# The end of a second output projection: when a stored tile is fetched back, and which of two tiles is normalised first

## The chip, the cores and the metric

The kernel runs on one core of a Trainium2 chip. The metric is the device time of one execution in microseconds (us); less is better. PE is the matrix engine (PEld its weight loads), DVE the vector engine, ACT the scalar engine, POOL the GpSimd engine, SP the engine that here issues the transfers.

## The reference, cut to what matters

Two hybrid layers are followed by a second block. Each layer ends in an output projection with a gate, a scaled residual and a layer norm; the second block begins with an RMS norm and a wide projection of the result.

```python
def hybrid_layer(x, cond, ...):              # DEPTH = 2 layers
    ...
    y = jnp.concatenate([y_a, y_b], axis=-1) @ w_out
    return layer_norm(ALPHA * x + gate[:, None, :] * y, ln_g, ln_b)

def second_block(x, p, norm_pre, w_in, ...):
    B, S, _ = x.shape
    ...
        h = rms_norm(x, norm_pre[i])
        (aq, ak, av, az, dq, dk, dv, db, da, dz, gate_att, gate_dn) = split_cols(h @ w_in[i])
        ...
```

x is 1024 rows of 1024 columns in float32; a tile is 128 rows, so there are eight tiles, 0 to 7.

## The kernel before

`stage_first_output` runs once for each layer. The second run (layer 1) is given an object `ahead` of class `InputsAhead`, which does the first steps of the next stage, `stage_attention_inputs`, inside this one. Only that run is touched.

**The projection.** Float32 products are made of three passes of a rounded type: every operand is split in a high part (a copy on ACT) and a low part (a subtraction on POOL or DVE). The tiles are worked on in the order 1, 2, 3, 0, 4, 5, 6, 7 (`ORDER`); a *position* is a place in that order, so that tile 0 stands at position 3 and tiles 4 to 7 at positions 4 to 7. For one position PE runs 48 matmuls (L1650) over `ys` (`oys`, the split input, L1691 on ACT and L1719 on POOL) into two of eight PSUM banks.

**DVE's step for position n** is the loop at L1747: the gate times the PSUM sum (L1758), plus ALPHA times the residual row `oxb` (L1762), statistics (L1763 to L1766, after which `s_mv` counts up), and then the two closing operations of position n-1 (L1771, L1773), after which `s_o` counts up and SP stores that tile (L1621). POOL's loop makes the factor 1/sqrt(var + eps) of each position with two tiny operations (L1728, L1730), which L1773 waits for. The three buffers `ozb` take turns.

**What `ahead` adds.** Tile 1 and tile 0 of the stored sum are fetched back (L309; tile 1 into `fx`, tile 0 into the staging buffer `ostg` number 2), their squares are summed on ACT (`square`, L329, shown as ACTIVATE and ACTIVATION_READ_ACCUMULATOR), POOL makes a factor of each (`rstd`, L335 and L337 on `frs_ahead`), DVE multiplies the tile by it (`normalise`, L341), PE transposes tile 0 (`turn`, L161), and ACT scales the transposed tile (`scale`, L352 and L356). Eight slices of the next weight matrix are fetched by `load_w` (L314) and split by ACT (`w_hi`, L318) and POOL (`w_lo`, L322) through four places of 256 KB in `ostg` 0 and 1: slices 4 to 7 can be fetched only when `w_lo` has emptied a place.

**What sets the order.** Each engine runs its instructions in the order in which they are written; a wait for a semaphore holds all that stands behind it on that engine. In the loops of the four engines the `ahead` calls stand between the steps of given positions:

- SP, step n: load of the next residual row, store of position n-1 after `s_o`, then after that store at n = 3 the fetch of tile 1, the norm weights and slices 0 to 3; at n = 5 the fetch of tile 0, which waits until tile 0's own store has landed (`wait_stored(0)`); at n = 5 and 6 slices 4, 5 and 6, 7.
- ACT: `w_hi` of slices 0 to 3 behind the input copy of position 6; behind that of position 7 the squares of tiles 0 and 1, then `w_hi` of slices 4 to 7, then `scale`.
- POOL, step n: low part of the input of position n+3, factor of position n, at n = 3 to 6 two `w_lo`, then at n = 5 and 6 the factor of tile 0 and of tile 1.
- DVE: `normalise` of tile 0 ahead of the step of position 6, of tile 1 ahead of that of position 7.

All engines meet at a barrier (L116 to L118) before the next stage begins; nothing of the next stage is issued ahead of it.

Of the kernel before, what the change touches and what calls it, by code (L numbers as in the profile page):

```python
# [26 lines left out]
NT = SEQ // P  # L27
# [193 lines left out]
class FirstTile:  # L221
# [32 lines left out]
    def rstd(self, pool):  # L254
        pool.memset(self.power[:, :], -0.5).then_inc(self.s_pow, 1)
        pool.wait_ge(self.s_mv, 1)
        pool.tensor_scalar(self.rs[:, :], self.mv[:, 1:2], LN_EPS, None, ALU.add).then_inc(self.s_pow, 1)
        pool.wait_ge(self.s_pow, 2)
        pool.tensor_tensor(self.rs[:, :], self.rs[:, :], self.power[:, :], ALU.pow).then_inc(self.s_rstd, 1)
# [7 lines left out]
    def turn(self, pe):  # L267
        pe.wait_ge(self.s_xn, 1)
        turn_tile(pe, self.k, 0, self.x, KC).then_inc(self.s_xT, 1)
# [10 lines left out]
class InputsAhead:  # L280
# [43 lines left out]

    def square(self, act, n):
        act.wait_ge(self.s_x[n], 16)
        if n:
            act.wait_ge(self.s_sx, n)
        act.activation(self.hf[:, :], self.x[n][:, :], ACT.Square, accum_out=self.ss[:, n:n + 1]).then_inc(self.s_sx, 1)  # L329

    def rstd(self, pool, n):
        if n == 0:
            pool.memset(self.power[:, :], -0.5).then_inc(self.s_pow, 1)
        pool.wait_ge(self.s_sx, n + 1)
        pool.tensor_scalar(self.rs[:, n:n + 1], self.ss[:, n:n + 1], 1.0 / D, EPS, ALU.mult, ALU.add).then_inc(self.s_pow, 1)  # L335
        pool.wait_ge(self.s_pow, n + 2)
        pool.tensor_tensor(self.rs[:, n:n + 1], self.rs[:, n:n + 1], self.power[:, :], ALU.pow).then_inc(self.s_rx, 1)  # L337

    def normalise(self, dve, n):
        dve.wait_ge(self.s_rx, n + 1)  # L340
        dve.tensor_scalar(self.x[n][:, :], self.x[n][:, :], self.rs[:, n:n + 1], None, ALU.mult).then_inc(self.s_xn, 1)  # L341

    def turn(self, pe):
        pe.wait_ge(self.s_xn, 1)
        turn_tile(pe, self.k, 0, self.x[0], KC).then_inc(self.s_xT, 1)

    def scale(self, act):
# [1196 lines left out]
def stage_first_output(k, l, x_in, x_out, first, ahead, block, begun):  # L1544
    nc, t, ps = k.nc, k.t, k.ps
    with ExitStack() as ctx:
# [32 lines left out]
        @block.sync  # L1579
        def _(sp):  # L1580
            def load_y(n):
                if n >= LEAD + YF:
                    sp.wait_ge(s_ylo, n - YF + 1)
                m = ORDER[n]
                sp.dma_start(yf[n % YF][:, :, :], t["yTd"][:, :, m * P:(m + 1) * P]).then_inc(s_yl[n % YF], 16)

            sp.wait_ge(begun.s_pv, begun.values)
            for kc in range(begun.EARLY_W, KC):
                if kc >= STAGING:
                    sp.wait_ge(s_wlo, kc - STAGING + 1)  # L1590
                begun.load_w(sp, (kc,))
                if kc == STAGING:
                    for i in range(2):
                        sp.wait_ge(begun.s_bst[i], 16 * begun.stores)
                        sp.wait_ge(begun.s_ast[i], 16 * begun.stores)
                    load_y(LEAD)
                    load_y(LEAD + 1)
            sp.dma_start(gb[:, 0, :], t["ln_g"][l:l + 1, :].to_broadcast([P, D])).then_inc(s_gb, 16)
            sp.dma_start(gb[:, 1, :], t["ln_b"][l:l + 1, :].to_broadcast([P, D])).then_inc(s_gb, 16)
            def load_x(n):  # L1600
                m = ORDER[n]
                sp.dma_start(xb[n % 2][:, :], x_in[m * P:(m + 1) * P, :]).then_inc(s_x[n % 2], 16)

            def wait_stored(tile):
                p = ORDER.index(tile)
                sp.wait_ge(s_st[p % 3], 16 * (p // 3 + 1))

            load_x(0)
            for n in range(NT + 1):
                if n:  # L1610
                    sp.wait_ge(s_mv, n)
                if 1 < n < NT - LEAD:
                    load_y(n + LEAD)
                if n + 1 < NT:
                    load_x(n + 1)
                if ahead and n == NT:
                    ahead.store_h(sp)
                if n:
                    sp.wait_ge(s_o, n)
                    m = ORDER[n - 1]  # L1620
                    sp.dma_start(x_out[m * P:(m + 1) * P, :], zb[(n - 1) % 3][:, :]).then_inc(s_st[(n - 1) % 3], 16)  # L1621
                if first and n == 3:
                    first.load_w(sp)
                if first and n == 5:
                    wait_stored(0)
                    first.load_x(sp, x_out)
                if ahead and n == 3:
                    wait_stored(1)
                    sp.wait_ge(s_wlo, KC)
                    ahead.load_x(sp, 1)  # L1630
                    ahead.load_npre(sp)
                    for v in range(4):
                        ahead.load_w(sp, v)
                if ahead and n == 5:
                    wait_stored(0)
                    ahead.load_x(sp, 0)
                if ahead and n in (5, 6):
                    ahead.load_w(sp, 2 * n - 6)
                    ahead.load_w(sp, 2 * n - 5)
            for i in range(3):  # L1640
                sp.wait_ge(s_st[i], 16 * len(range(i, NT, 3)))
            if ahead:
                sp.wait_ge(ahead.s_st, 16)
# [34 lines left out]
        @block.scalar  # L1678
        def _(act):
            def y_hi(n):  # L1680
                if n < LEAD:
                    act.wait_ge(begun.s_yl[n], 16)
                else:
                    act.wait_ge(s_yl[n % YF], 16 * (len(range(LEAD + (n - LEAD) % YF, n + 1, YF))))
                if n == 1:
                    act.wait_ge(begun.s_pv, begun.values)
                if n == LEAD:
                    act.wait_ge(s_ylo, LEAD)
                if n >= YS:
                    act.wait_ge(s_mm, n - YS + 1)  # L1690
                act.activation(ys[n % YS][:, 0], (begun.yf[n] if n < LEAD else yf[n % YF])[:, :, :], ACT.Copy).then_inc(s_yhi, 1)  # L1691

            act.wait_ge(begun.s_qk, begun.scores)
            for kc in range(KC):
                if kc < LEAD:
                    y_hi(kc)
                act.wait_ge(s_wl[kc % STAGING], 16 * (kc // STAGING + 1))
                act.activation(w[:, 0, kc, :], stg[kc % STAGING][:, :], ACT.Copy).then_inc(s_whi, 1)
            for n in range(LEAD, NT):
                y_hi(n)  # L1700
                if ahead and n == NT - 2:
                    for v in range(4):
                        ahead.w_hi(act, v)
            if first:
                first.modulate(act)
            if ahead:
                ahead.square(act, 0)
                ahead.square(act, 1)
                for v in range(4, KC):
                    ahead.w_hi(act, v)  # L1710
                ahead.scale(act)

        @block.gpsimd
        def _(pool):
            pool.memset(power[:, :], -0.5).then_inc(s_pow, 1)

            def y_lo(n):
                pool.wait_ge(s_yhi, n + 1)
                pool.tensor_tensor(ys[n % YS][:, 1], (begun.yf[n] if n < LEAD else yf[n % YF])[:, :, :],  # L1719
                                   ys[n % YS][:, 0].bitcast(F32), ALU.subtract).then_inc(s_ylo, 1)  # L1720

            for n in range(LEAD):
                y_lo(n)
            for n in range(NT):
                if n + LEAD < NT:
                    y_lo(n + LEAD)
                pool.wait_ge(s_mv, n + 1)
                pool.tensor_scalar(rstd[:, n:n + 1], mv[:, n, 1:2], LN_EPS, None, ALU.add).then_inc(s_pow, 1)  # L1728
                pool.wait_ge(s_pow, n + 2)
                pool.tensor_tensor(rstd[:, n:n + 1], rstd[:, n:n + 1], power[:, :], ALU.pow).then_inc(s_rstd, 1)  # L1730
                if first and n == 6:
                    first.rstd(pool)
                if ahead and 3 <= n < 7:
                    ahead.w_lo(pool, 2 * n - 6)
                    ahead.w_lo(pool, 2 * n - 5)
                if ahead and 5 <= n < 7:
                    ahead.rstd(pool, n - 5)

        @block.vector
        def _(dve):  # L1740
# [5 lines left out]
            for n in range(NT + 1):  # L1746
                if first and n == 7:  # L1747
                    first.stats(dve)
                if first and n == 8:
                    first.normalise(dve)  # L1750
                if ahead and 6 <= n < NT:
                    ahead.normalise(dve, n - 6)
                if n < NT:
                    z = zb[n % 3]
                    if n >= 3:
# [2631 lines left out]
```

## Time and profile before

| what | value |
|---|---|
| median of 3 runs | 3461.86 us (3453.28 to 3467.61) |
| the profiled execution | 3461.83 us |
| its span, first to last instruction | 3460.0 us |
| PE busy in the span | 3073.5 us (89%) |
| DVE, ACT, POOL busy | 2075.8, 1384.6, 1145.8 us |

The profile is one execution. Times of its rows count from the start of the span; the execution is 1.83 us longer than the span. The stretch that the change touches lies between 1316 and 1380 us.

### The profile page before, as it was taken

To read this page: it belongs to the slowest core of one execution; us is meant where nothing else is said; L and a number is where in the kernel's file an instruction comes from. 1 tells how busy PE (TensorE), PEld (TensorE's weight loads), DVE (VectorE), ACT (ScalarE), POOL (GpSimd) and SP (SyncE) were. 2 spreads that over 40 slices of the span, in tenths; PEclk is the share of its full clock that TensorE was granted. 3 is DMA by queue.
4 is the path that set the end of the run, shared out by engine and by line. 5 is a ranking of instruction groups with operands and counts; after the bars stand their busy time and mean duration, and the time that the engine had idled before them with its cause. 6 is when DMAs were issued, how large, how long until landed. Compare 5 with 4: busy or idle time off the path is not lost. (4 is left out here: it accounts for less than half of the span.)

```text
span 3460.0 us, 44468 instructions
## 1 busy us (share of the span) xinstructions
PE 3073.5 (89%) x16273; PEld 2512.4 (73%) x16273; DVE 2075.8 (60%) x3903; ACT 1384.6 (40%) x2740; POOL 1145.8 (33%) x1250
## 2 busy tenths in 40 slices
PE   5899989978998996889999998878879787899988
PEld 3578866846786675778888886778767787788777
DVE  6689976666997746767761015478755786111323
ACT  1266466124664641336652213454324543121222
POOL 2236422321562314421014332244422443424320
PEclk9999999999999998999999999999989999999999
DMA  6322334521333244300002123133131421413421
GB/s 216 116 74 89 104 110 131 175 100 38 89 92 131 89 134 148 103 25 1 1 28 86 49 84 98 39 81 82 48 104 38 92 71 53 155 49 110 140 88 43
DMA packets 227147, 303.15 MB, mean 88 GB/s; under 512 B 40911, under 2 KB 142031, under 8 KB 224753
## 3 DMA queue, kind: packets, MB, share of 16 engines
q1 hardware_dynamic: 215410, 279.33, 26.7%
q10 hardware_dynamic: 11520, 20.98, 1.7%
q8 instruction: 130, 2.13, 0.3%
q14 instruction: 87, 0.71, 0.1%
HBM read 241.91 MB, written 58.33 MB: 87 GB/s over the span
## 5 line engine op out<-in xcount | busy, mean ns | idle before, releaser
L815 PE MATMUL psum<-qs,hT 128*128 128x512 f32 x1344 | 309.3, 392 | 6.2 <-POOL qs L900 6.2
L815 PEld LDWEIGHTS psum<-qs,hT 128*128 128x128 f32 x1344 | 254.0, 189 | 61.5 <-issue 5.4
L2432 PE MATMUL psum<-bhsn,bringn 128*128 128x512 f32 x1152 | 265.0, 392 | 14.4 <-POOL bringn L2488 13.6
L2787 PE MATMUL psum<-hTs,cws 128*128 128x512 f32 x1056 | 262.2, 410 | 17.0 <-POOL hTs L3080 15.2
L2432 PEld LDWEIGHTS psum<-bhsn,bringn 128*128 128x128 f32 x1152 | 217.9, 189 | 61.5 <-issue 14.0
L2787 PEld LDWEIGHTS psum<-hTs,cws 128*128 128x128 f32 x1056 | 209.5, 200 | 62.4 <-POOL hTs L3080 15.6
L2432 PE MATMUL psum<-bhsa,bringa 128*128 128x512 f32 x1056 | 241.7, 391 | 2.7 <-POOL bringa L2488 2.7
L2432 PEld LDWEIGHTS psum<-bhsa,bringa 128*128 128x128 f32 x1056 | 199.3, 189 | 44.7 <-issue 3.1
L980 DVE TENSOR_SCALAR_CACHE_REDUCE junk<-score,cand 128x384 uint8<-128x384 f32 x248 | 186.8, 809 | 2.2
L1650 PE MATMUL psum<-w_out,oys 128*128 128x512 f32 x768 | 180.8, 397 | 6.2 <-DVE w_out L1744 4.6
L1650 PEld LDWEIGHTS psum<-w_out,oys 128*128 128x128 f32 x768 | 146.5, 192 | 41.0 <-issue 5.8
L862 ACT ACTIVATE sign<-key,wbias 128x896 bf16<-128x896 f32 x124 | 134.5, 1085 | 47.0 <-POOL wbias L906 37.1
L1937 PE MATMUL psum<-fw,fhs 128*128 128x512 f32 x576 | 141.2, 405 | 10.4 <-POOL fw L1893 10.4
L1937 PEld LDWEIGHTS psum<-fw,fhs 128*128 128x128 f32 x576 | 110.4, 194 | 38.0 <-POOL fw L1893 12.9
L3139 DVE SCALAR_TENSOR_TENSOR cacc<-craw,taps,cacc 128x1024 f32<-128x1024 f32 x96 | 132.6, 1381 | 3.4
L900 POOL TENSOR_TENSOR qs<-stg,qs 128x512 fp32r<-128x512 f32 x80 | 111.5, 1407 | 37.6 <-ACT qs L836 34.1
L1316 ACT ACTIVATE pm<-pm,nm 128x384 f32<-128x384 f32 (+7 forms) x128 | 99.2, 775 | 47.9 <-DVE nm L1428 47.1
L2266 DVE TENSOR_REDUCE amx<-psum 128x1 f32<-128x1024 f32 x64 | 78.3, 1224 | 64.3 <-PE psum L2136 64.3
L1226 PE MATMUL psum<-ks,qs 128*128 128x512 f32 (+3 forms) x384 | 106.3, 388 | 11.4 <-DVE mx L1425 11.3
L1425 DVE CUSTOM_DVE_ANT_0 pm<-psum,score 128x384 f32<-128x384 f32 (+5 forms) x96 | 85.0, 886 | 46.9 <-PE psum L1226 38.0
L2488 POOL TENSOR_TENSOR bringn<-bstgn,bringn 128x512 fp32r<-128x512 f32 x48 | 62.9, 1315 | 146.3 <-ACT bringn L2459 146.3
L2488 POOL TENSOR_TENSOR bringa<-bstga,bringa 128x512 fp32r<-128x512 f32 x47 | 63.7, 1359 | 143.4 <-ACT bringa L2459 143.4
(524 smaller groups left out, 7048.6 us busy)
## 6 DMA issues: line engine op xcount, KB each, us to landing
stg<-in_w_in SPq DMA_DIRECT2D x96, 256.0 KB, 2.7
score<-in_w_ada SPq DMA_DIRECT2D x32, 512.0 KB, 3.8
pj<-ptmp ACTq DMA_DIRECT2D x64, 256.0 KB, 2.1
dlb<-blocks SPq DMA_DIRECT2D x32, 512.0 KB
dlb<-in_w_in SPq DMA_DIRECT2D x22, 512.0 KB, 4.0
wa<-in_w_ada SPq DMA_DIRECT2D x8, 1024.0 KB, 8.3
ostg<-in_w_out SPq DMA_DIRECT2D x16, 512.0 KB, 5.3
x<-ozb SPq DMA_DIRECT2D x16, 512.0 KB, 3.1
```

What stands on the lines that cost most here:

```text
L815: mm = pe.matmul(bank(m), lhs, rhs, start=(kc == 0 and x == 0), stop=(kc == KC - 1 and x == 2))
L862: act.activation(sign[:, wide[b]], key[:, wide[b]], ACT.Sign, bias=wbias[:, b:b + 1], accum_out=wcnt[:, b:b + 1]).then_inc(s_cnt[b], 1)
L900: pool.tensor_tensor(dst[:, 1, :], stg[n % STAGING][:, :], dst[:, 0, :].bitcast(F32), ALU.subtract).then_inc(s_lo, 1)
L980: ins = dve.tensor_scalar(junk[:, SC_OFF[b]:SC_OFF[b + 1]], spans[b], s1, 0.0, op, ALU.add, accum_out=cnt[:, b:b + 1])
L1226: mm = pe.matmul(ps[:, 2 * (n % 2) + c // HALF, 0:m], h.qs[:, hd, i * P:(i + 1) * P], h.ks[:, x, c:c + m], start=(x == 0), stop=(x == 1))
L1316: act.activation(pm[n % PM][:, 0:keys], pm[n % PM][:, 0:keys], ACT.Exp, bias=nm[:, n:n + 1], scale=scale, accum_out=rs[:, n:n + 1]).then_i ...
L1650: mm = pe.matmul(ps[:, 2 * (n % SLOTS) + half, :], ys[n % YS][:, a, kc, :], w[:, b, kc, half * HALF:(half + 1) * HALF], start=(kc == 0 and ...
L1937: mm = pe.matmul(ps[:, 2 + u % 3, :], hs[n % 2][:, i, kc, :], w[c][:, j, kc, :], start=(kc == 0 and x == 0), stop=(kc == KC - 1 and x == 2))
L2432: mm = pe.matmul(ps[:, m, :], lhs[:, fs], h, start=(kc == 0 and x == 0), stop=(kc == KC - 1 and x == 2))
L2488: pool.tensor_tensor(ring[:, n % RING, 1, :], stg[n % STAGING][:, :], ring[:, n % RING, 0, :].bitcast(F32), ALU.subtract).then_inc(s_lo, 1)
L2787: mm = pe.matmul(ps[:, u % 4, :], w, h, start=(kc == 0 and x == 0), stop=(kc == KC - 1 and x == 2))
L3139: link(dve.scalar_tensor_tensor(acc[:, :], r[:, s:s + SEQ], taps[:, c, s:s + 1], acc[:, :], ALU.mult, ALU.add))
```

## The change

On SP the fetch of tile 0 moves ahead of the wait for, and the store of, position 4. Tile 1 is squared, given its factor and normalised first, tile 0 second, with the semaphore counts turned round to fit. On ACT tile 1's square moves ahead of the weight copies of slices 0 to 3. On POOL the two factors move one step up and ahead of the `w_lo` of their step. On DVE the two normalisations move one position up: tile 1 ahead of position 5, tile 0 ahead of position 6. No instruction is added or removed.

```diff
@@ class InputsAhead
     def square(self, act, n):
         act.wait_ge(self.s_x[n], 16)
-        if n:
-            act.wait_ge(self.s_sx, n)
+        if n == 0:
+            act.wait_ge(self.s_sx, 1)
...
     def rstd(self, pool, n):
-        if n == 0:
+        if n == 1:
             pool.memset(self.power[:, :], -0.5).then_inc(self.s_pow, 1)
-        pool.wait_ge(self.s_sx, n + 1)
+        pool.wait_ge(self.s_sx, 2 - n)
...
     def normalise(self, dve, n):
-        dve.wait_ge(self.s_rx, n + 1)
+        dve.wait_ge(self.s_rx, 2 - n)
...
     def turn(self, pe):
-        pe.wait_ge(self.s_xn, 1)
+        pe.wait_ge(self.s_xn, 2)
@@ stage_first_output, SP
+                if ahead and n == 5:
+                    wait_stored(0)
+                    ahead.load_x(sp, 0)
                 if n:
                     sp.wait_ge(s_o, n)
...
-                if ahead and n == 5:
-                    wait_stored(0)
-                    ahead.load_x(sp, 0)
@@ ACT
                 if ahead and n == NT - 2:
+                    ahead.square(act, 1)
                     for v in range(4):
                         ahead.w_hi(act, v)
...
                 ahead.square(act, 0)
-                ahead.square(act, 1)
@@ POOL
+                if ahead and n == 4:
+                    ahead.rstd(pool, 1)
+                if ahead and n == 5:
+                    ahead.rstd(pool, 0)
                 if ahead and 3 <= n < 7:
                     ahead.w_lo(pool, 2 * n - 6)
                     ahead.w_lo(pool, 2 * n - 5)
-                if ahead and 5 <= n < 7:
-                    ahead.rstd(pool, n - 5)
@@ DVE
-                if ahead and 6 <= n < NT:
-                    ahead.normalise(dve, n - 6)
+                if ahead and 5 <= n < 7:
+                    ahead.normalise(dve, 6 - n)
```

DVE before, from the closing of position 4 to the start of position 7 (`fx1` is tile 1, `ostg2` tile 0; `ozb2`, `ozb0`, `ozb1` hold positions 5, 6, 7, and before that `ozb1` holds position 4):

```order
L1773 SCALAR_TENSOR_TENSOR ozb1_1<-ozb1_1,orstd_1,ogb_1 128x1024
L341 TENSOR_SCALAR ostg2_1_8178<-ostg2_1_8178,frs_ahead 128x1024
L1758 TENSOR_TENSOR ozb0_1<-psum,gate 128x1024
L1762 SCALAR_TENSOR_TENSOR ozb0_1<-oxb0_1,ozb0_1 128x1024
L1763 BN_STATS ost_1<-ozb0_1 128x6
L1764 BN_STATS ost_1<-ozb0_1 128x6
L1765 BN_AGGR omv_1<-ost_1 128x2
L1766 ISA
L1771 SCALAR_TENSOR_TENSOR ozb2_1<-ozb2_1,omv_1,ogb_1 128x1024
L1773 SCALAR_TENSOR_TENSOR ozb2_1<-ozb2_1,orstd_1,ogb_1 128x1024
L341 TENSOR_SCALAR fx1<-fx1,frs_ahead 128x1024
L1758 TENSOR_TENSOR ozb1_1<-psum,gate 128x1024
```

DVE now, from the closing of position 3 to the start of position 6 (line numbers of the loop are two higher in the changed kernel):

```order
L1775 SCALAR_TENSOR_TENSOR ozb0_1<-ozb0_1,orstd_1,ogb_1 128x1024
L341 TENSOR_SCALAR fx1<-fx1,frs_ahead 128x1024
L1760 TENSOR_TENSOR ozb2_1<-psum,gate 128x1024
L1764 SCALAR_TENSOR_TENSOR ozb2_1<-oxb1_1,ozb2_1 128x1024
L1765 BN_STATS ost_1<-ozb2_1 128x6
L1766 BN_STATS ost_1<-ozb2_1 128x6
L1767 BN_AGGR omv_1<-ost_1 128x2
L1768 ISA
L1773 SCALAR_TENSOR_TENSOR ozb1_1<-ozb1_1,omv_1,ogb_1 128x1024
L1775 SCALAR_TENSOR_TENSOR ozb1_1<-ozb1_1,orstd_1,ogb_1 128x1024
L341 TENSOR_SCALAR ostg2_1_8178<-ostg2_1_8178,frs_ahead 128x1024
L1760 TENSOR_TENSOR ozb0_1<-psum,gate 128x1024
```

The two normalisations stood ahead of positions 6 and 7, and stand ahead of 5 and 6; position 7 follows the closing of position 5 at once.

POOL before, from the low part of position 7's input:

```order
L1719 TENSOR_TENSOR oys1_1<-oyf1_1,oys1_1 128x1024
L1728 TENSOR_SCALAR orstd_1<-omv_1 128x1
L1730 TENSOR_TENSOR orstd_1<-orstd_1,opow_1 128x1
L322 TENSOR_TENSOR fw0<-ostg1_1_8177,fw0 128x512 x2
L1728 TENSOR_SCALAR orstd_1<-omv_1 128x1
L1730 TENSOR_TENSOR orstd_1<-orstd_1,opow_1 128x1
L322 TENSOR_TENSOR fw0<-ostg0_1_8176,fw0 128x512 x2
L333 MEMSET fpow_ahead 128x1
L335 TENSOR_SCALAR frs_ahead<-fss_ahead 128x1
L337 TENSOR_TENSOR frs_ahead<-frs_ahead,fpow_ahead 128x1
```

POOL now, from the same operation:

```order
L1719 TENSOR_TENSOR oys1_1<-oyf1_1,oys1_1 128x1024
L1728 TENSOR_SCALAR orstd_1<-omv_1 128x1
L1730 TENSOR_TENSOR orstd_1<-orstd_1,opow_1 128x1
L333 MEMSET fpow_ahead 128x1
L335 TENSOR_SCALAR frs_ahead<-fss_ahead 128x1
L337 TENSOR_TENSOR frs_ahead<-frs_ahead,fpow_ahead 128x1
L322 TENSOR_TENSOR fw0<-ostg1_1_8177,fw0 128x512 x2
L1728 TENSOR_SCALAR orstd_1<-omv_1 128x1
L1730 TENSOR_TENSOR orstd_1<-orstd_1,opow_1 128x1
L335 TENSOR_SCALAR frs_ahead<-fss_ahead 128x1
L337 TENSOR_TENSOR frs_ahead<-frs_ahead,fpow_ahead 128x1
L322 TENSOR_TENSOR fw0<-ostg0_1_8176,fw0 128x512 x2
```

The first factor (now tile 1's) stands behind the factor of position 4 instead of behind slices 4 and 5; the second (tile 0's) behind the factor of position 5 instead of behind slices 6 and 7.

## Rows read from the trace of the kernel before

**Rows 1.** PE's timeline: start and duration in us, work, idle before and releaser

```profile
1290.90 54.70 PE L1650 MATMUL psum<-w_out,oys 128*128 128x512 f32 x240 [0.97 <-POOL oys L1719]
1350.09 1.94 PE L161 MATMUL psum<-cst,ostg 128*128 128x128 f32 x8 [4.49 <-DVE ostg L341]
1380.11 1.94 PE L161 MATMUL psum<-cst,fx 128*128 128x128 f32 x8 [28.08 <-PEq L118]
```

**Rows 2.** DVE's timeline, 1323 to 1375 us

```profile
1323.95 1.22 DVE L1758 TENSOR_TENSOR ozb<-psum,gate 128x1024 f32<-128x1024 f32 x1
1327.88 3.28 DVE L1762 SCALAR_TENSOR_TENSOR ozb<-oxb,ozb 128x1024 f32<-128x1024 f32 x1 [2.71 <-DMA oxb<-x]
...
1334.27 2.19 DVE L1773 SCALAR_TENSOR_TENSOR ozb<-ozb,orstd,ogb 128x1024 f32<-128x1024 f32 x1
1349.19 0.75 DVE L341 TENSOR_SCALAR ostg<-ostg,frs_ahead 128x1024 f32<-128x1024 f32 x1 [12.73 <-POOL frs_ahead L337]
1349.86 1.22 DVE L1758 TENSOR_TENSOR ozb<-psum,gate 128x1024 f32<-128x1024 f32 x1
1351.12 1.23 DVE L1762 SCALAR_TENSOR_TENSOR ozb<-oxb,ozb 128x1024 f32<-128x1024 f32 x1
...
1353.95 1.28 DVE L1771 SCALAR_TENSOR_TENSOR ozb<-ozb,omv,ogb 128x1024 f32<-128x1024 f32 x1
1355.26 1.28 DVE L1773 SCALAR_TENSOR_TENSOR ozb<-ozb,orstd,ogb 128x1024 f32<-128x1024 f32 x1
1364.58 0.75 DVE L341 TENSOR_SCALAR fx<-fx,frs_ahead 128x1024 f32<-128x1024 f32 x1 [8.04 <-POOL frs_ahead L337]
...
1373.17 1.28 DVE L1773 SCALAR_TENSOR_TENSOR ozb<-ozb,orstd,ogb 128x1024 f32<-128x1024 f32 x1
```

**Rows 3.** POOL's timeline, 1327 to 1357 us

```profile
1327.69 2.39 POOL L1719 TENSOR_TENSOR oys<-oyf,oys 128x1024 fp32r<-128x1024 f32 x1 [1.26 <-ACT oys L1691]
...
1331.86 3.52 POOL L322 TENSOR_TENSOR fw<-ostg,fw 128x512 fp32r<-128x512 f32 x2
...
1345.73 2.48 POOL L322 TENSOR_TENSOR fw<-ostg,fw 128x512 fp32r<-128x512 f32 x2 [8.53 <-ACT fw L318]
1348.15 0.10 POOL L333 MEMSET fpow_ahead<- 128x1 f32 x1
1348.34 0.19 POOL L335 TENSOR_SCALAR frs_ahead<-fss_ahead 128x1 f32<-128x1 f32 x1
...
1354.05 1.26 POOL L1728 TENSOR_SCALAR orstd<-omv 128x1 f32<-128x1 f32 x1 [4.89 <-DVEq L1766]
1355.40 1.58 POOL L1730 TENSOR_TENSOR orstd<-orstd,opow 128x1 f32<-128x1 f32 x1
```

**Rows 4.** ACT's timeline, 1322 to 1361 us

```profile
1322.33 0.63 ACT L318 ACTIVATE fw<-ostg 128x512 fp32r<-128x512 f32 x1 [6.06 <-DMA ostg<-in_w_in]
...
1326.55 1.06 ACT L1691 ACTIVATE oys<-oyf 128x1024 fp32r<-128x1024 f32 x1 [1.14 <-DMA oyf<-yTd]
1342.74 1.06 ACT L329 ACTIVATE ostg<-ostg 128x1024 f32<-128x1024 f32 x1 [15.12 <-DMA ostg<-x]
...
1360.44 1.25 ACT L318 ACTIVATE fw<-ostg 128x512 fp32r<-128x512 f32 x2 [14.27 <-DMA ostg<-in_w_in]
```

**Rows 5.** SP's timeline: issues of three transfers

```profile
1324.07 0.33 SPq L1621 DMA_DIRECT2D x<-ozb  x1
...
1336.86 0.43 SPq L309 DMA_DIRECT2D ostg<-x  x1
...
1356.95 1.26 SPq L314 DMA_DIRECT2D ostg<-in_w_in  x2
```

**Rows 6.** Issue to landing, us (last figure): tile 1's fetch, issued at 1316.85

```profile
fx<-x SPq DMA_DIRECT2D x1, 512.0 KB, 4.4
```

**Rows 7.** The same: tile 0's store, issued at 1324.07

```profile
x<-ozb SPq DMA_DIRECT2D x1, 512.0 KB, 5.0
```

**Rows 8.** The same: weight slice 4, issued at 1337.33

```profile
ostg<-in_w_in SPq DMA_DIRECT2D x1, 256.0 KB, 6.1
```

More of the change, by code:

```diff
@@ L326, in square @@
         act.wait_ge(self.s_x[n], 16)
-        if n:
-            act.wait_ge(self.s_sx, n)
+        if n == 0:
+            act.wait_ge(self.s_sx, 1)
         act.activation(self.hf[:, :], self.x[n][:, :], ACT.Square, accum_out=self.ss[:, n:n + 1]).then_inc(self.s_sx, 1)
     def rstd(self, pool, n):
-        if n == 0:
+        if n == 1:
             pool.memset(self.power[:, :], -0.5).then_inc(self.s_pow, 1)
-        pool.wait_ge(self.s_sx, n + 1)
+        pool.wait_ge(self.s_sx, 2 - n)
         pool.tensor_scalar(self.rs[:, n:n + 1], self.ss[:, n:n + 1], 1.0 / D, EPS, ALU.mult, ALU.add).then_inc(self.s_pow, 1)
-        pool.wait_ge(self.s_pow, n + 2)
+        pool.wait_ge(self.s_pow, 3 - n)
         pool.tensor_tensor(self.rs[:, n:n + 1], self.rs[:, n:n + 1], self.power[:, :], ALU.pow).then_inc(self.s_rx, 1)
     def normalise(self, dve, n):
-        dve.wait_ge(self.s_rx, n + 1)
+        dve.wait_ge(self.s_rx, 2 - n)
         dve.tensor_scalar(self.x[n][:, :], self.x[n][:, :], self.rs[:, n:n + 1], None, ALU.mult).then_inc(self.s_xn, 1)
     def turn(self, pe):
-        pe.wait_ge(self.s_xn, 1)
+        pe.wait_ge(self.s_xn, 2)
         turn_tile(pe, self.k, 0, self.x[0], KC).then_inc(self.s_xT, 1)
```

## The prediction

> **What bounds the kernel now.** I read PE's timeline first, since PE is the busiest engine of the whole kernel. It tells where the stage's end lies: the projection's matmuls run without a gap from 1290.90 to 1345.60, and the next stage's first matrix work begins at 1380.11 [rows 1]. In the 34.5 us between, PE does eight transposes (1.94 us) and nothing else, so PE does not set this end. DVE's timeline shows what does. DVE runs its step for position 5 from 1323.95 to 1336.46, stands idle for 12.73 us until tile 0's factor comes, runs position 6 until 1356.54, stands idle for 8.04 us until tile 1's factor comes, and then runs position 7 and the last closing until 1374.45 [rows 2]. From there to the next stage's first work are 5.66 us (last store and barrier) [rows 1, 2].
>
> The other three timelines say why the factors come late. The fetch of tile 0 is issued at 1336.86, behind the store that waits for DVE, and lands when ACT starts its square, at 1342.74: 5.9 us [rows 4, 5]. Two squares, two weight copies and two weight subtractions follow, and only then POOL makes the factor, from 1348.15 on [rows 3]. DVE's step for position 6, held by this, holds the store whose issue comes ahead of slices 6 and 7. These are issued at 1356.95 and land 3.5 us later (1360.44), and their split stands ahead of tile 1's factor [rows 4, 5]. So both waits of DVE, 20.8 us in all, hang on an order of issue and not on work. The stage barrier keeps everything later behind this end: whatever the end gains is gained whole.
>
> **The change part by part.** I follow DVE's new order in time, with its three prices. A normalisation costs 0.67 us from start to next start (1349.19 to 1349.86). One step (gate, residual, statistics, closing of the position before) costs 6.68 us when nothing holds it (1349.86 to 1356.54), of which the closing pair is the last 2.59 (1353.95 to 1356.54) [rows 2].
>
> *Tile 1's factor.* Tile 1's fetch lands at 1316.85 + 4.4 = 1321.25 [rows 6]. ACT is idle then (6.06 us, until 1322.33), so the square, 1.24 us by tile 0's, delays the first weight copy by about 0.2 us; ACT has another 1.14 us of idle time ahead of position 7's input copy, which waits for its own transfer [rows 4]. So the square moved ahead of the weight copies costs nothing while that transfer covers it. POOL ends position 7's low part at 1327.69 + 2.39 = 1330.08, then makes position 4's factor and tile 1's: a pair takes 0.85 us and the memset 0.19 more (1348.15, 1348.34, DVE's start 1349.19), so 1330.08 + 0.85 + 1.04 = 1331.97 [rows 2, 3]. I take 1332.0.
>
> *Position 5.* DVE reaches this place at 1324.0 and now waits 8 us for that factor: a new wait, with all of DVE's later work behind it. PE is not behind it: its position 7 needs only the gate of position 3. Two old stalls vanish in it, 2.71 us for a residual row and 2.05 us in a 3.28 us operation against 1.23 undisturbed [rows 2]. Normalise and step: 1332.0 + 0.67 + 6.68 = 1339.3. To this comes contention with POOL, below. I take 0.8 and put the end of position 4's closing at 1340.1, against 1336.46 before.
>
> *Tile 0.* Its store is issued at 1324.07 and lands 5.0 us later, at 1329.1 [rows 5, 7]. The moved wait holds SP only until then, and what stands behind it on SP is the store that now waits until 1340.1 anyway: free. The fetch lands after 4.4 to 5.9 us, by 1335, and the square ends by 1336.3, in an idle ACT. POOL's turn is later: position 5's factor can begin when its statistics are ready, 1340.1 - 2.59 = 1337.5, and then takes 2.93 us beside DVE's closing pair (1354.05 to 1356.98), and tile 0's factor 0.85 more [rows 3]: 1341.3. DVE waits 1.2 us here instead of 12.73.
>
> *Positions 6 and 7.* 1341.3 + 0.67 + 6.68 = 1348.7 ends position 5's closing. Slices 4 and 5 are issued behind position 4's store, near 1340.5; landing takes 3.5 to 6.1 us [rows 4, 5, 8], so POOL's two subtractions fall on the closing pair. I add 1.1: 1349.8. Position 7 has no normalisation ahead of it now, and PE's sum has been ready since 1345.6: step to 1356.5. Slices 6 and 7 are issued with the store at 1349.8 and are split from about 1354.4 on, on top of this step's closing. In the old order DVE stood still during that work. The last closing pair (2.59) then waits in turn for position 7's factor, which stands behind slice 7 on POOL. Without contention the end is 1356.5 + 2.6 = 1359.1; with two subtractions in the way and the factor late, 1362.0. I take 1361.5. The old end was 1374.45, so the gain is **13.0 us**.
>
> *The price of contention.* DVE operations with two inputs from SBUF stretch while POOL runs a tensor operation: 3.28 us against 1.23 (L1762) beside the 2.39 us one, 2.19 against 1.28 (L1773) beside a weight subtraction, and POOL's pair of weight subtractions takes 3.52 us instead of 2.48 [rows 2, 3]. So each of the six moved or newly overlapped subtractions (slices 2 to 7) can cost DVE 0 to 1.1 us. With none of it, and no wait at tile 0, the chain is 1332.0 + 0.67 + 6.68 + 0.67 + 6.68 + 6.68 + 2.59 = 1356.0, a gain of 18.5. With all of it, and landings of 6.1 us for slices 6 and 7, I get 1364.7, a gain of 9.8. I stay near the dear end, because rows of both kinds, L1762's and L1773's, show nearly the full price wherever the two met. Below nothing the price can't go: no row shows an operation shortened by a neighbour.
>
> No row shows the normalisation (one input from SBUF) beside a busy POOL; I bound that at 0 to 1.1 us, and took it within the 0.8. The Trainium skill, page "SBUF — State Buffer", section "SBUF: two separate sides", says that DVE and GpSimd share one port pair as an exclusive lock held for a whole instruction, and counts on DVE's side also operations in a 2-port mode. By that rule the normalisation of tile 1 waits for slice 2's subtraction, which POOL starts in the same moment, and the end comes about 0.5 us later than without it. The trace's stretched rows agree with the lock for two-input operations; for the normalisation nothing here shows it.
>
> *The rest.* The transposes follow the matmuls at once, at 1345.6, since both normalisations are done by 1342. Before, PE's eight took 1.94 us at 1350.09, and as long at 1380.11 [rows 1]; they are off the path both times, and PE still idles for some 20 us before the next stage, so I count nothing for its clock.
>
> **The rivals.** *The gain is larger.* If slices and closings miss each other, the end is near 1356.0: 3461.8 - 18.5 = 3443.3. The subtractions' arrival within a closing pair is a matter of a few tenths of a us; against it, three pairs would all have to be missed. *The wait only changes its place.* DVE now waits at position 5; if tile 0's or the weights' transfers land late as well (the store, the slices and the residual of position 7 crowd together near 1341), or something behind the barrier gives it back, little is left: 3456 to 3462. Against it: nothing of the next stage is issued ahead of the barrier, and the crowd's worst row, 6.1 us, is in my dear end. *Slower than before.* The place is ACT's queue. Tile 1's square now waits for its fetch ahead of four weight copies and position 7's input copy, from which tile 1's factor, all of DVE's chain and PE's last 48 matmuls hang. ACT's slack is 1.14 us; beyond it each us by which the fetch lands late moves the end by one. It starts to be a loss when the fetch lands 1.1 + 13.0 us late, near 1335.4, and 20 us more would give some 3482. Landings in these rows take 3.5 to 6.1 us [rows 4 to 8], against 18.5 needed. *Nothing moves:* the order of the built program shows both normalisations moved, so I leave this out.
>
> **How the numbers follow.** The profiled execution (3461.83) and the median (3461.86) agree, so the sum holds for either: 3461.8 - 13.0 = 3448.8, say **3449**. Chances: the forecast (gain 9.8 to 16) 0.73, the larger gain 0.12, the wait that changes place 0.12, slower 0.03. Mechanism alone gives 3443 to 3452; the three runs spread from 8.6 below to 5.8 above their median, and a median of a few runs may lie about 5 us off: the range is 3438 to 3458. Half a per cent is 17.3 us, about what a measurement of this kernel can tell from no change, so a time below 3444.5 counts as faster: most of the larger gain and the lower tail of the forecast, 0.24 together. Slower by as much has 0.03, and 0.73 lie within.
>
> **What would show it.** In the profile of the changed kernel: tile 0's fetch issued near 1329; DVE idle for about 8 us ahead of tile 1's normalisation near 1332, and about 1 us ahead of tile 0's near 1341; weight subtractions beside stretched closings at 1346 to 1360; DVE's last closing near 1361.5, the next stage's first transposes near 1367; PE's matmuls still ending near 1345.6. The prediction is wrong if DVE waits long at a third place, if PE's matmuls end later, or if the stages behind the barrier take another time than before.

## The result, and the profile after

| | before | changed |
|---|---|---|
| median of 16 runs each | 3462.05 us (3453.28 to 3468.62) | 3448.57 us (3438.66 to 3457.94) |
| ratio, 95% interval | | 0.9963 (0.9954 to 0.9973) |
| the profiled execution, its span | 3461.83, 3460.0 us | 3457.94, 3456.1 us |

The kernel is 13.5 us faster; 13.0 were forecast. The profiled execution of the changed kernel is the slowest of its 16, so its span is only 3.9 us shorter. PE's timeline of the changed kernel shows why this does not contradict the median (answers to [rows 1]):

```profile
1297.30 54.70 PE L1650 MATMUL psum<-w_out,oys 128*128 128x512 f32 x240 [0.97 <-POOL oys L1719]
1351.84 1.03 PE L161 MATMUL psum<-cst,ostg 128*128 128x128 f32 x8
1373.20 1.94 PE L161 MATMUL psum<-cst,fx 128*128 128x128 f32 x8 [20.33 <-PEq L118]
```

The projection's matmuls end at 1352.00, 6.4 us later than in the execution before. The last 240 of them also begin 6.4 us later (1297.30 against 1290.90), ahead of everything that the change moves. From that end to the next stage's first transposes, which I call **the gap**, are 21.20 us, against 1380.11 - 1345.60 = 34.51 us before: 13.31 us less. Behind it the execution is 3.0 us longer (2082.9 against 2079.9 us), and 6.4 - 13.3 + 3.0 gives the 3.9. In the profiles of the ten kernels of this study PE's end lies between 1342.65 and 1352.00 us: this is how far two executions differ before they reach the changed stretch. The gap is free of that, so I compare gaps, and times of rows by their distance from PE's end. Gaps have a spread of their own, which was not measured, as each kernel has one profile. A hint of its size is position 5's residual row, which no edit touches: in the six kernels where DVE waits for it, it lands 16.95 to 17.98 us ahead of PE's end. A difference between two gaps of well under 1 us therefore shows nothing by itself.

DVE's timeline of the changed kernel, to be read beside [rows 2]:

```profile
1338.52 1.78 DVE L341 TENSOR_SCALAR fx<-fx,frs_ahead 128x1024 f32<-128x1024 f32 x1 [7.92 <-POOL frs_ahead L337]
1340.22 1.21 DVE L1760 TENSOR_TENSOR ozb<-psum,gate 128x1024 f32<-128x1024 f32 x1
...
1345.62 1.28 DVE L1775 SCALAR_TENSOR_TENSOR ozb<-ozb,orstd,ogb 128x1024 f32<-128x1024 f32 x1
1348.27 0.75 DVE L341 TENSOR_SCALAR ostg<-ostg,frs_ahead 128x1024 f32<-128x1024 f32 x1 [1.37 <-POOL frs_ahead L337]
...
1354.34 2.17 DVE L1775 SCALAR_TENSOR_TENSOR ozb<-ozb,orstd,ogb 128x1024 f32<-128x1024 f32 x1
1356.43 1.21 DVE L1760 TENSOR_TENSOR ozb<-psum,gate 128x1024 f32<-128x1024 f32 x1
...
1361.82 2.17 DVE L1775 SCALAR_TENSOR_TENSOR ozb<-ozb,orstd,ogb 128x1024 f32<-128x1024 f32 x1
1363.91 2.29 DVE L1773 SCALAR_TENSOR_TENSOR ozb<-ozb,omv,ogb 128x1024 f32<-128x1024 f32 x1
1367.04 1.29 DVE L1775 SCALAR_TENSOR_TENSOR ozb<-ozb,orstd,ogb 128x1024 f32<-128x1024 f32 x1 [0.84 <-POOL orstd L1730]
```

The waits of 12.73, 8.04 and 2.71 us are gone; in their place stand 7.92 us ahead of position 5, 1.37 at tile 0 and 0.84 ahead of the last closing. Four operations are stretched from 0.75 or 1.28 to 1.78 to 2.29 us. POOL's timeline names their partners (answers to [rows 3]):

```profile
1337.94 0.55 POOL L337 TENSOR_TENSOR frs_ahead<-frs_ahead,fpow_ahead 128x1 f32<-128x1 f32 x1
1338.45 3.00 POOL L322 TENSOR_TENSOR fw<-ostg,fw 128x512 fp32r<-128x512 f32 x2
...
1353.15 2.28 POOL L322 TENSOR_TENSOR fw<-ostg,fw 128x512 fp32r<-128x512 f32 x1 [0.37 <-ACT fw L318]
...
1361.39 3.73 POOL L322 TENSOR_TENSOR fw<-ostg,fw 128x512 fp32r<-128x512 f32 x2 [4.15 <-ACT fw L318]
1365.09 1.20 POOL L1728 TENSOR_SCALAR orstd<-omv 128x1 f32<-128x1 f32 x1
```

Each stretched operation of DVE has a weight subtraction of POOL beside it. The lost time is inside DVE's busy time: the profile shows it as longer operations and not as idle time. That POOL is the cause is tested below.

### The profile page after: what moved, and what is told of

It is laid out like the page before. It is cut to its first block and busy times, and to the rows that moved or that the text cites. A ratio compares the mean times of both kernels' runs of the same rounds, so it can differ in the third digit from the quotient of the medians.

```text
span 3456.1 us, 44468 instructions
## 1 busy us (share of the span) xinstructions
PE 3081.2 (89%) x16273; PEld 2517.6 (73%) x16273; DVE 2092.1 (61%) x3903; ACT 1384.8 (40%) x2740; POOL 1143.0 (33%) x1250
```

## The experiments

Eight more kernels were run, each 5 to 11 times beside the kernel before. The gap is from one profile of each, the ratio from all its runs.

| kernel | gap us | median us (beside the kernel before) | ratio (95% interval) |
|---|---|---|---|
| before | 34.51 | | |
| early fetch alone | 32.48 | 3456.01 (3461.77) | 0.9985 (0.9974 to 0.9995) |
| new order alone | 26.29 | 3452.65 (3461.77) | 0.9974 (0.9966 to 0.9983) |
| tile 1 fetched late | 23.83 | 3452.32 (3459.70) | 0.9975 (0.9966 to 0.9984) |
| the change | 21.20 | 3448.57 (3462.05) | 0.9963 (0.9954 to 0.9973) |
| last split behind the factor | 19.13 | 3443.62 (3461.77) | 0.9949 (0.9936 to 0.9962) |
| normalisations one later | 17.71 | 3444.02 (3461.77) | 0.9956 (0.9940 to 0.9972) |
| normalisations one later, slices early, last split behind the factor | 15.98 | 3445.03 (3459.70) | 0.9956 (0.9943 to 0.9969) |
| normalisations one later, slices early | 15.79 | 3441.59 (3459.70) | 0.9954 (0.9940 to 0.9968) |
| normalisations one later, slices early, scaled tile stored sooner | 15.22 | 3439.35 (3457.87) | 0.9943 (0.9927 to 0.9958) |

**The early fetch alone.** To the kernel before:

```diff
+                if ahead and n == 5:
+                    wait_stored(0)
+                    ahead.load_x(sp, 0)
                 if n:
                     sp.wait_ge(s_o, n)
...
-                if ahead and n == 5:
-                    wait_stored(0)
-                    ahead.load_x(sp, 0)
```

> Only SP's early fetch of tile 0; order of squares, factors and normalisations as before. The gap is the time from the end of PE's projection matmuls to the first transposes of the next stage: 34.5 us before, 21.2 in the changed kernel. Theory A (the gain needs both the early fetch and the new order): factor 0 still stands behind the split of slices 4 and 5, which are fetched behind position 4's store, so DVE's wait ahead of position 6 shrinks only by some 4 us (12.7 to about 8.7), the wait ahead of position 7 stays 8.0; gap 30.5, about 3458 us. Rival B (the early fetch alone is the gain): gap near 21 to 24, about 3449.

The gap fell by 2.0 us, not by 4 and far from 13. Rival B falls. (The median fell by 5.8 us; the interval of its ratio allows anything from 1.7 to 9.0.) ACT's timeline of this run:

```profile
1334.42 1.06 ACT L329 ACTIVATE ostg<-ostg 128x1024 f32<-128x1024 f32 x1 [4.62 <-DMA ostg<-x]
...
1344.49 1.26 ACT L318 ACTIVATE fw<-ostg 128x512 fp32r<-128x512 f32 x2 [7.67 <-DMA ostg<-in_w_in]
```

And DVE's:

```profile
1336.48 2.20 DVE L1773 SCALAR_TENSOR_TENSOR ozb<-ozb,orstd,ogb 128x1024 f32<-128x1024 f32 x1
1348.70 0.75 DVE L341 TENSOR_SCALAR ostg<-ostg,frs_ahead 128x1024 f32<-128x1024 f32 x1 [10.02 <-POOL frs_ahead L337]
```

Tile 0 is in its place 10 us before slice 4, and DVE's wait is still 10.02 us, 2.7 less than before and not 4: the factor stands behind slices 4 and 5, and slice 4 took 5.4 us to land (issued at 1339.07) although the fetch of tile 0 was out of its way, against 6.1 before [rows 8]. The 2.7 us are made up of this 0.7, of 0.5 by which slice 4 is issued sooner behind DVE's step, and of 1.6 from ACT's two squares: before, slice 4 had landed at 1343.4 and waited for them until 1345.04. DVE's step for position 5 ended 0.7 us later against PE's end, which leaves 2.0.

**The new order alone.** The change without its edit on SP.

```diff
-                if ahead and n == 5:
-                    wait_stored(0)
-                    ahead.load_x(sp, 0)
                 if n:
                     sp.wait_ge(s_o, n)
...
+                if ahead and n == 5:
+                    wait_stored(0)
+                    ahead.load_x(sp, 0)
```

> Everything of the change but the early fetch: tile 0 is fetched behind position 4's store, as before. Theory A: DVE waits 8 us ahead of position 5 as in the changed kernel, so that store comes some 4 us later than before, tile 0 lands near 1346, and DVE waits about 8 us ahead of position 6 as well, but no longer ahead of position 7: gap 28.4 (25 to 30), about 3456 us. Rival B (the fetch alone is the gain): gap 34 or more, 3462 or slower. Rival C (the order alone is the gain, the fetch is hidden): gap 21 to 22.

The gap is 26.29 us: 8.2 less than before, inside the range but 2.1 under its middle. DVE's timeline of this run, its two waits:

```profile
1338.04 1.77 DVE L341 TENSOR_SCALAR fx<-fx,frs_ahead 128x1024 f32<-128x1024 f32 x1 [7.87 <-POOL frs_ahead L337]
...
1353.14 1.75 DVE L341 TENSOR_SCALAR ostg<-ostg,frs_ahead 128x1024 f32<-128x1024 f32 x1 [6.72 <-POOL frs_ahead L337]
```

Tile 0's fetch, issued at 1346.81, landed in 4.2 us (ACT's square begins at 1351.05), where I had 5.9. Rivals B and C both fall. Alone the two parts give 2.0 and 8.2 us, together 13.3: the early fetch is worth 5.1 us once the factor no longer stands behind the slices.

**The normalisations one position later.** To the changed kernel:

```diff
-                if ahead and 5 <= n < 7:
-                    ahead.normalise(dve, 6 - n)
+                if ahead and 6 <= n < NT:
+                    ahead.normalise(dve, 7 - n)
```

> The changed kernel with DVE's two normalisations one position later (tile 1 ahead of 6, tile 0 ahead of 7), so that DVE does not wait for tile 1's factor ahead of position 5. Theory A (that new 8 us wait lies on the chain until PE's own end binds): position 5 starts some 8 us earlier, position 7 starts when PE has finished it or just after; gap 17.6 (15 to 19), 3.6 us under the changed kernel, about 3445 us. Rival D (the 8 us wait is hidden behind PE's end, which binds anyway): gap 21, no change against the changed kernel.

The gap is 17.71 us, 3.5 less, and rival D falls. The wait of 7.9 us ahead of position 5 did lie on the chain, but not with all of these 3.5 us. Position 7's gate begins at 1348.14, 2.0 us behind PE's end (1346.17); in the changed kernel it begins 4.4 us behind it. These 2.5 us are what DVE's earlier start is worth, and the rest of the wait is covered, since position 5 waits for its residual row again. Another 1.3 us come from the last step, where one closing operation less is stretched (1.27 for 2.29 us) and the wait for the last factor is 0.53 instead of 0.84 us. Behind DVE's end 0.3 us are lost again, as the last store lands in 2.9 instead of 2.6 us. DVE's timeline of this run:

```profile
1328.92 3.29 DVE L1764 SCALAR_TENSOR_TENSOR ozb<-oxb,ozb 128x1024 f32<-128x1024 f32 x1 [2.97 <-DMA oxb<-x]
...
1337.27 1.77 DVE L341 TENSOR_SCALAR fx<-fx,frs_ahead 128x1024 f32<-128x1024 f32 x1
...
1346.47 1.75 DVE L341 TENSOR_SCALAR ostg<-ostg,frs_ahead 128x1024 f32<-128x1024 f32 x1
1348.14 1.21 DVE L1760 TENSOR_TENSOR ozb<-psum,gate 128x1024 f32<-128x1024 f32 x1
...
1355.65 1.27 DVE L1773 SCALAR_TENSOR_TENSOR ozb<-ozb,omv,ogb 128x1024 f32<-128x1024 f32 x1
1357.45 1.28 DVE L1775 SCALAR_TENSOR_TENSOR ozb<-ozb,orstd,ogb 128x1024 f32<-128x1024 f32 x1 [0.53 <-POOL orstd L1730]
```

**The last split behind the factor.** To the changed kernel:

```diff
-                if ahead and 3 <= n < 7:
-                    ahead.w_lo(pool, 2 * n - 6)
-                    ahead.w_lo(pool, 2 * n - 5)
+                if ahead and n in (3, 4, 5, 7):
+                    ahead.w_lo(pool, 2 * min(n, 6) - 6)
+                    ahead.w_lo(pool, 2 * min(n, 6) - 5)
```

> The changed kernel with POOL's subtractions of slices 6 and 7 behind position 7's factor instead of ahead of it. Theory A (in the last step POOL's subtractions hold DVE's closings by about 1 us each and the last factor by 0.8): the gap falls by 1.0 to 2.1 us, to 19.1 to 20.2; the closing of position 6 loses its stretch (1.28 instead of 2.17 us), and one subtraction may still meet the last closing. Rival E (the stretch of DVE's operations has another cause, and POOL's order does not matter): gap 21.2, stretched closings as in the changed kernel.

The gap is 19.13 us, 2.1 less, at the good end of theory A. DVE's timeline of this run:

```profile
1352.21 1.28 DVE L1775 SCALAR_TENSOR_TENSOR ozb<-ozb,orstd,ogb 128x1024 f32<-128x1024 f32 x1
1353.41 1.28 DVE L1773 SCALAR_TENSOR_TENSOR ozb<-ozb,omv,ogb 128x1024 f32<-128x1024 f32 x1
1354.72 2.17 DVE L1775 SCALAR_TENSOR_TENSOR ozb<-ozb,orstd,ogb 128x1024 f32<-128x1024 f32 x1
```

And POOL's:

```profile
1352.33 1.58 POOL L1730 TENSOR_TENSOR orstd<-orstd,opow 128x1 f32<-128x1 f32 x1
1353.88 4.14 POOL L322 TENSOR_TENSOR fw<-ostg,fw 128x512 fp32r<-128x512 f32 x2
```

Only POOL's order is changed, and the stretch moved with the subtraction: from the closing of position 6 (2.17, now 1.28) to the last operation (1.29, now 2.17). That DVE's stretches come from POOL's subtractions is thereby shown, and rival E falls.

**Tile 1 fetched late.** To the changed kernel:

```diff
-                    ahead.load_x(sp, 1)
                     ahead.load_npre(sp)
                     for v in range(4):
                         ahead.load_w(sp, v)
+                    ahead.load_x(sp, 1)
```

> The changed kernel with the fetch of tile 1 issued behind slices 0 to 3 instead of ahead of them, so that it lands 3 to 5 us later. Theory A (from ACT's slack on, each us of delay of tile 1's fetch moves DVE's chain by one, as the slower rival of the prediction has it): ACT's square ends some 4.5 us later, four weight copies and position 7's input copy follow, factor 1 and with it DVE's position 5 come 3.2 us later; PE is not held; gap 24.4 (23 to 26) against 21.2. Rival F (the delay is absorbed by waits further down, as at tile 0's factor or PE's end): gap 21 to 22.

ACT's timeline of this run:

```profile
1329.66 1.06 ACT L329 ACTIVATE ostg<-fx 128x1024 f32<-128x1024 f32 x1 [9.63 <-DMA fx<-x]
...
1330.72 2.18 ACT L318 ACTIVATE fw<-ostg 128x512 fp32r<-128x512 f32 x4
1332.81 1.05 ACT L1691 ACTIVATE oys<-oyf 128x1024 fp32r<-128x1024 f32 x1
```

And DVE's wait:

```profile
1338.16 1.78 DVE L341 TENSOR_SCALAR fx<-fx,frs_ahead 128x1024 f32<-128x1024 f32 x1 [10.10 <-POOL frs_ahead L337]
```

By distance from PE's end (1349.08 here) the square begins 4.9 us later than in the changed kernel (1327.67 there), the copy of position 7's input 2.6 us later, DVE's normalisation 2.6 us later, and the gap is 2.6 us longer, 23.83. ACT absorbed 2.3 us: the idle time ahead of position 7's input copy is gone (1.41 us in the changed kernel), and its four weight copies run without a pause. What was left of the delay reached the gap whole. Rival F falls.

**Two steps further.** The kernel with the normalisations one later, with slices 4 to 7 fetched ahead of the store's wait; and the same with the last split behind the factor.

```diff
+                if ahead and n in (5, 6):
+                    ahead.load_w(sp, 2 * n - 6)
+                    ahead.load_w(sp, 2 * n - 5)
                 if n:
                     sp.wait_ge(s_o, n)
...
-                if ahead and n in (5, 6):
-                    ahead.load_w(sp, 2 * n - 6)
-                    ahead.load_w(sp, 2 * n - 5)
```

> The kernel with DVE's normalisations one position later (gap 17.7), and besides slices 4 to 7 fetched ahead of the wait for the store of positions 4 and 5 instead of behind it. Theory A (what is left beyond PE's end is one step, one closing pair, the last store and the barrier, 6.7 + 2.6 + 5.2 us, plus POOL's subtractions in the way): slices 6 and 7 are split before position 7's closings, which lose their stretches and the last wait for a factor; the subtractions now meet position 6's closing; gap 16.0 (14.8 to 16.8), about 3444 us. Rival G (the subtractions cost the same wherever they fall): gap 17.7, no change.

> As the run before, but with the subtractions of slices 6 and 7 behind position 7's factor. Theory A: position 6's closing and tile 0's normalisation are free of POOL as well, so position 7 starts when PE ends it or within 1 us of it; in return one subtraction may meet the last closing (1 us). Gap 15.2 to 16.5, within 0.8 us of the run before on either side. Rival G: gap 17.7.

The gaps are 15.79 and 15.98 us, which one profile of each can't tell apart. Rival G falls: where the subtractions fall does matter. In the kernel with slices early tile 0's normalisation is not stretched (0.74 us, against 1.75 with the normalisations one later alone), and position 7's gate begins 0.1 us behind PE's end (1347.99) instead of 2.0. This is the size of the whole gain of 1.9 us; some 0.5 of it comes from position 5's residual row, which landed 0.7 us earlier; its fetch is issued ahead of all that the edit moves. The last closings have no stretch left and gain 0.6 us, but the last store takes 0.5 back (3.4 us to land instead of 2.9). The subtractions of slices 6 and 7 meet the residual's operation, and not position 6's closing as expected:

```profile
1347.22 0.74 DVE L341 TENSOR_SCALAR ostg<-ostg,frs_ahead 128x1024 f32<-128x1024 f32 x1
1348.10 1.22 DVE L1760 TENSOR_TENSOR ozb<-psum,gate 128x1024 f32<-128x1024 f32 x1
1349.36 2.05 DVE L1764 SCALAR_TENSOR_TENSOR ozb<-oxb,ozb 128x1024 f32<-128x1024 f32 x1
...
1354.33 1.28 DVE L1775 SCALAR_TENSOR_TENSOR ozb<-ozb,orstd,ogb 128x1024 f32<-128x1024 f32 x1
1355.53 1.28 DVE L1773 SCALAR_TENSOR_TENSOR ozb<-ozb,omv,ogb 128x1024 f32<-128x1024 f32 x1
1356.85 1.28 DVE L1775 SCALAR_TENSOR_TENSOR ozb<-ozb,orstd,ogb 128x1024 f32<-128x1024 f32 x1
```

**The scaled tile stored sooner.** To the kernel with slices early:

```diff
-                if ahead and n == NT:
+                if ahead and n == NT - 1:
                     ahead.store_h(sp)
```

> The kernel with slices 4 to 7 fetched early (gap 15.8), and the store of the scaled tile ahead of the wait for position 6's store instead of behind it. In the profiles so far the last store of the sum lands 3.4 us after its issue where the scaled tile's store went out 2.0 us earlier, and 2.6 us where that was 2.4 to 3.9 us earlier. Theory H (the two stores crowd each other): the last store lands in 2.6 us and the gap falls by 0.8, to 15.0. Rival I (the landing time has another cause): gap 15.8. In the time of an execution this can't be told from the run of e6: 3440 to 3446 us either way.

The last store's issue to landing (last figure, us), in the kernel with slices early:

```profile
x<-ozb SPq DMA_DIRECT2D x1, 512.0 KB, 3.4
```

And in this one:

```profile
x<-ozb SPq DMA_DIRECT2D x1, 512.0 KB, 2.6
```

The scaled tile's store was issued at 1351.44, 6.7 us ahead of the last one instead of 2.0, and the last landed 0.8 us faster, as theory H has it. The gap fell by 0.6 only, as DVE ended 0.2 us later; by itself this difference would show nothing, and what it rests on is the landing time. Its ratio, 0.9943, is the lowest of the study; its interval overlaps those of the kernels above it in the table, and with its edge (0.9954 to 0.9958) that of the change. That it ends the stage 6.0 us sooner than the change is shown by the gaps; by the time of the whole alone it is not, as the two intervals overlap.

## Why the prediction was right, and where not

Distances are from PE's end, by the forecast and in the changed kernel's trace.

- **Tile 1's factor and the new wait ahead of position 5.** Forecast: normalisation at -13.6, behind 8 us of waiting. Measured: -13.5, behind 7.92. How much of this wait lies on the chain, the kernel with the normalisations one later shows: position 7 starts 2.5 us sooner there.
- **Tile 0.** Forecast: fetch issued at -16.5, landing in 4.4 to 5.9 us, DVE waits 1.2 us. Measured: -16.3, 3.2 us (1335.68 to 1338.90), 1.37 us. The landing was better than my bounds and was of no use, as POOL's pair beside the closing sets this time, as the prediction said.
- **Position 4's closing.** Forecast -5.5; measured -5.1. The term of 0.8 for contention was 1.03 us, all of it the normalisation of tile 1 (1.78 against 0.75).
- **Position 5's closing.** Forecast +4.2; measured +4.5 (one stretch, 0.89, for the 1.1 in the sum).
- **The last closing.** Forecast +15.9, and +16.4 if two subtractions and the factor all held it; measured +16.3. Two stretches (0.89 and 1.01 us) and the wait for position 7's factor (0.84) stand there as described. I had taken 0.5 us off for no reason that a row gave; nearly the whole price was paid.
- **From the last closing to the next stage: the step that failed.** The prediction carried 5.66 us over unchanged. Measured: 1373.20 - 1368.33 = 4.87, 0.79 us less. I had not looked at the store of the scaled tile (`hTd`), which goes out 2.05 us before the last store in the kernel before, and 3.87 us in the changed one. In its place the runs show that the last store lands in 3.4 us with the one distance and in 2.6 with the other. SP's issues, before and then changed:

```profile
1372.43 0.59 SPq L365 DMA_DIRECT2D hTd<-ostg  x1
1374.48 0.33 SPq L1621 DMA_DIRECT2D x<-ozb  x1
```

```profile
1364.49 0.59 SPq L365 DMA_DIRECT2D hTd<-ostg  x1
1368.36 0.33 SPq L1624 DMA_DIRECT2D x<-ozb  x1
```

- So the forecast of 13.0 against 13.3 in the gap holds two misses of opposite sign: DVE's chain 0.4 us later, the tail 0.8 us shorter. That they partly cancel is luck.
- **The slower rival** has the right place and, at the one delay that was tried, the right law, with a slack that was too small: 2.3 us, not 1.14. **The larger gain** did not come, since no subtraction of slices 2, 5, 6 and 7 missed DVE. **The wait that only changes its place** did not come either: from the next stage's first transposes to the end the ten profiles take 2071.1 to 2082.9 us, so the changed kernel's 3.0 us more lie within what executions differ by, though at the upper end. The medians keep the whole 13.5 us.
## What to carry to other kernels

When an engine waits for a small factor, follow the queue in which the factor stands: here five tiny operations stood behind weight work that hung, through a store, on the waiting engine itself. Fetching the data sooner gave 2.0 us until the order of the work behind it was changed too. A step moved ahead for that reason should go no further than the moment its input is ready, since an in-order engine passes the wait on to all that follows: one position later was worth another 3.5 us, 2.5 of them by DVE's earlier start.

## What was not expected of the hardware

The normalisation has one input from SBUF and no row of before showed it beside a busy POOL. In the changed kernel it takes 1.78 us there and 0.75 us alone. The 1.03 us more are near the length of the subtraction that POOL began 0.07 us ahead of it (1.24 us, half of the pair's 2.48 [rows 3]), as if it waited for that one to end. The Trainium skill has such a rule in "SBUF — State Buffer", section "SBUF: two separate sides": the port pair that DVE and GpSimd share is an exclusive lock for a whole instruction, also for operations of DVE in a 2-port mode. The trace agrees, in six kernels, with 1.75 to 1.78 us. The prediction, by this rule, had the end come 0.5 us later; the stretch is 1.03 us at its place. That the normalisation runs in such a mode no run shows by itself.

Where the last store of 512 KB goes out 2.0 us behind the scaled tile's, of the same size, it lands in 3.4 us (three kernels); at 2.5 us it was 2.9 (one kernel, which the last expectation left out), and 2.6 at 2.4 (one kernel) and from 2.9 us on (five). The 0.8 us stood on the path to the barrier. In all but two kernels position 6's store goes out 0.4 us before the scaled tile's, so it may have a part in this. Whether the stores share bandwidth or wait for one another's end was not tried.
